# Latent mixers of a two-block transformer: weight columns in blocks of 512 over two pieces, attention values in pairs of heads

## What was changed

A block of the input projection or of the gates is now 512 columns wide. It comes in two pieces, each with four k tiles of the 512 columns, and takes two PSUM banks, one for each token half, that stay claimed over both pieces. The first 608 columns are projected together, in two column halves of 304 for each token half, in four banks, over three pieces of 3, 3 and 2 k tiles. Number and size of the other pieces stay as they were. The neighborhood attention's values are computed for two heads at a time, head by head in turn in the two partition halves, and copied out for both at once; its decay fills move from steps 8 and 9 to 6 and 8. The transposed low-rank gate inputs go to `acc` instead of a bank. The products of the gated attention's states come in another order, with the partition halves in turn. ScalarE's and VectorE's code follows the new order.

The diff, cut to its core:

```diff
@@ -84,8 +84,9 @@
 Z_CQ, Z_CKV, Z_KR, Z_GT = 3104, 3360, 3616, 3680
 Z_IN = Z_GT
 
-Z_TILES = (12, 13, 14, 0, 1, 2, 3, 10, 11, 4, 5, 6, 7, 8, 9)
-Z_W = [min(COLS, Z_IN - i * COLS) for i in Z_TILES]
+WIDE = 512
+Z_HALF = (Z_IN - Z_GL) // 2
+Z_FIRST_KS = ((0, 3), (3, 6), (6, KD))
 
 
 G_FFN, G_MIX, G_FFN1, G_MIX2, G_FFN2 = 0, 32, 48, 64, 80
@@ -110,7 +111,7 @@
 
 FFN_PIECES = [SLOT] * (3 * CHUNKS)
 MIXER_PIECES = [[SLOT] * (6 + 4 + 12 + 8), [KD * w for w in SA_W] + [SLOT] * 4]
-MIXER_PIECES += [[KD * w for w in Z_W[0:6]] + [2 * MLA_H * MLA_QK, SLOT] + [KD * w for w in Z_W[6:]]
+MIXER_PIECES += [[(k1 - k0) * 2 * Z_HALF for k0, k1 in Z_FIRST_KS] + [SLOT] * 2 + [2 * MLA_H * MLA_QK] + [SLOT] * 11
                  + [SLOT] * (3 * (4 + 2) + 4)] * 2
 STAGES = 3 * len(MIXER_PIECES)
 PIECES = [n for m in MIXER_PIECES for n in FFN_PIECES + m + FFN_PIECES]
@@ -166,6 +167,9 @@
         self.uses[b] += 1
         self.filled[b] += not by_piece
         return b
+
+    def skip(self, n):
+        self.next = (self.next + n) % 4
 
 
 class Thread:
...
@@ -1064,9 +1069,48 @@
                     if root and i == 1 and a == 0:
                         root_col_tensor(t)
                 mm.then_inc(piece_done, 1)
-                if root and i == 1:
+                if root and i == 1 and feature_major:
                     root_row_tensor(t)
                 h_waits = None
+
+        def take_pair(t):
+
+            return t.banks.take(), t.banks.take(by_piece=True)
+
+        def claim_pair(t):
+
+            return claim(t), claim(t, by_piece=True)
+
+        def slot_part(s, part, k, w):
+            return parts[part][:, s, 0:k * w].rearrange("p (k c) -> p k c", k=k)
+
+        def load_pair(t, w, c):
+
+            for g in range(2):
+                load(t, cols_of(w, c, WIDE)[:, 4 * g:4 * g + 4, :])
+
+        def pair_tensor(t, pair, g):
+
+            pe = t.e
+            s = arrived(t)
+            for a in range(TT):
+                for k in range(4):
+                    for p, q in PASSES:
+                        mm = pe.matmul(bank_of(pair[a]), hT[:, p, 4 * g + k, a * P:(a + 1) * P],
+                                       slot_part(s, q, 4, WIDE)[:, k, :], start=(g == 0 and k == 0 and p + q == 0),
+                                       stop=(g == 1 and k == 3 and p == 1))
+                if g and a == 0:
+                    mm.then_inc(full[pair[0]], 1)
+            mm.then_inc(piece_done, 1)
+
+        def pair_scalar(t, pair, dst, done, func=ACT.Copy, scale=root_col):
+
+            for a in range(TT):
+                if a == 0:
+                    t.e.wait_ge(full[pair[0]], t.banks.filled[pair[0]])
+                else:
+                    t.e.wait_ge(piece_done, SLOTS + done)
+                t.e.activation(dst[:, a, :], bank_of(pair[a]), func, scale=scale[:, a:a + 1]).then_inc(taken[pair[a]], 1)
 
         def project_scalar(t, dsts, func=ACT.Copy):
 
...
@@ -2291,18 +2334,19 @@
 
 
         def triple_sync(t, l):
-            def load_z(tiles):
-                for i in tiles:
-                    load_cols(t, A["w_in_2"][l], i * COLS, min(COLS, Z_IN - i * COLS))
+            w = A["w_in_2"][l]
 
             def load_gates(n):
-                for i in range(4):
-                    load_cols(t, A["w_in_2"][l], Z_GT + n * D + i * COLS)
-
-            load_z(Z_TILES[0:6])
+                for i in range(2):
+                    load_pair(t, w, Z_GT + n * D + i * WIDE)
+
+            for k0, k1 in Z_FIRST_KS:
+                load(t, cols_of(w, Z_GL, 2 * Z_HALF)[:, k0:k1, :])
+            load_pair(t, w, Z_NQ)
             load_rows(t, A["mla_w_uq_2"][l], 0, MLA_H * MLA_QK)
             load_rows(t, A["mla_w_ukv_2"][l], 0)
-            load_z(Z_TILES[6:])
+            for c in (Z_NK, Z_GR, Z_NV, Z_GQ, Z_GV):
+                load_pair(t, w, c)
             load_gates(0)
             for r in (0, 2):
                 load_rows(t, A["w_br_na_2"][l], r)
...
@@ -2336,18 +2380,12 @@
                 made.append(evicted(t, b))
             return made
 
-        def gate_scalar(t, n):
-
-            act = t.e
-            b = t.banks.take(by_piece=True)
-            next_hi(t)
-            if n in (4, 8):
-                act.wait_ge(gt_free, t.see(gt_free))
-            act.wait_ge(piece_done, through(t))
-            c = n % 4 * COLS
-            for a in range(TT):
-                ins = act.activation(gt[:, a, c:c + COLS], halves(b)[:, a, :], ACT.Tanh, scale=root_half[:, a:a + 1])
-            ins.then_inc(taken[b], 1)
+        def gate_scalar(t, n, pair):
+
+            if n in (2, 4):
+                t.e.wait_ge(gt_free, t.see(gt_free))
+            c = n % 2 * WIDE
+            pair_scalar(t, pair, gt[:, :, c:c + WIDE], t.piece, ACT.Tanh, root_half)
 
         def branch_tensor(t, k0):
 
...
@@ -2420,18 +2458,20 @@
             t.see(acc_taken, 2)
 
 
-        def na_tensor(t, l):
+        def na_tensor(t, l, pair):
             pe = t.e
-            base = NA_H * l
+            base, pairs = NA_H * l, NA_H // 2 * l
             lo = lambda h: 64 * (h % 2)
-            state = {}
 
             def fill(i):
+                nonlocal pair
                 if i == 4:
                     flip_banks(t, lambda k, a: z[:, a, Z_GQ + k * P:Z_GQ + (k + 1) * P], 2)
                     flip_banks(t, lambda k, a: z[:, a, Z_GK + k * P:Z_GK + (k + 1) * P], 2)
-                if i in (8, 9):
-                    d, incl, rest = ((0, C_LE, C_GT), (1, C_GE, C_LT))[i - 8]
+                if i == 6:
+                    t.banks.skip(2)
+                if i in (6, 8):
+                    d, incl, rest = ((0, C_LE, C_GT), (1, C_GE, C_LT))[i // 2 - 3]
                     b = claim(t)
                     for j in range(2):
                         for a in range(TT):
@@ -2443,8 +2483,10 @@
                         mm = pe.matmul(bank[:, b, a * 256:(a + 1) * 256], late(rest, P), gg[:, d, a, :],
                                        start=True, stop=True)
                     mm.then_inc(full[b], 1)
+                if i in (3, 7):
+                    pair = claim_pair(t)
                 if i in NA_PIECES:
-                    project_tensor(t, [COLS])
+                    pair_tensor(t, pair, 1 if i in (1, 5) else 0)
 
             for i in range(NA_H + 3):
                 if i < NA_H and i % 2 == 0:
@@ -2458,6 +2500,18 @@
                             if a:
                                 mm.then_inc(na_score, 1)
                 fill(i)
+                if i >= 4 and i % 2 == 0:
+                    h0 = i - 4
+                    pe.wait_ge(na_flipped, base + h0 + 2)
+                    if h0:
+                        pe.wait_ge(na_lo, pairs + h0 // 2)
+                    for st in range(TT):
+                        for h in (h0, h0 + 1):
+                            r = lo(h)
+                            mm = pe.matmul(acc[r:r + 64, 3, 0:S], z[:, st, Z_NV + h * 64:Z_NV + (h + 1) * 64],
+                                           soft_pT[:, h % 2, st * S:(st + 1) * S], start=(st == 0), stop=(st == TT - 1),
+                                           skip_group_check=True)
+                    mm.then_inc(na_value, 1)
                 h = i - 2
                 if 0 <= h < NA_H:
                     pe.wait_ge(na_norm, base + h + 1)
@@ -2470,36 +2524,28 @@
                             o = st * S + a * P
                             mm = pe.transpose(acc[:, 2, o:o + P], soft[:, h % 3, a, st * P:(st + 1) * P], reverse)
                     mm.then_inc(na_flip, 1)
-                h = i - 3
-                if h >= 0:
-                    pe.wait_ge(na_flipped, base + h + 1)
-                    if h > 1:
-                        pe.wait_ge(na_lo, base + h - 1)
-                    r = lo(h)
-                    for st in range(TT):
-                        mm = pe.matmul(acc[r:r + 64, 3, 0:S], z[:, st, Z_NV + h * 64:Z_NV + (h + 1) * 64],
-                                       soft_pT[:, h % 2, st * S:(st + 1) * S], start=(st == 0), stop=(st == TT - 1),
-                                       skip_group_check=True)
-                    mm.then_inc(na_value, 1)
-            project_tensor(t, [COLS])
-            pe.wait_ge(na_lo, base + NA_H)
+            pair_tensor(t, pair, 1)
+            pe.wait_ge(na_lo, pairs + NA_H // 2)
             branch_tensor(t, 0)
 
         NA_PIECES = (1, 3, 5, 7)
 
-        def na_scalar(t, l):
+        def na_scalar(t, l, pair):
             act = t.e
-            base = NA_H * l
+            base, pairs = NA_H * l, NA_H // 2 * l
             tau = 1.0 / 16.0
 
             def fill(i):
+                nonlocal pair
                 if i == 4:
                     b = filled(t)
                     act.activation(gqT[:, :, :], bank_of(b).rearrange("p (j s) -> p j s", j=2), ACT.Copy,
                                    scale=float(GLA_DK) ** -0.5).then_inc(taken[b], 1)
                     t.banks.take()
-                if i in (8, 9):
-                    d = i - 8
```

(244 more changed lines are left out.)

65 lines of the change are left out of this document (40 added, 25 removed).

## The program it belongs to

```python
h = rms_norm_2(x, mix_norm[l])
z = h @ w_in[l]                      # 1024 x 6752
(na_q, na_k, na_v, gq, gk, gv, gr, gfl, gbl, c_q, c_kv, k_rope, gates) = split_cols_2(z, IN_SPLITS)
# widths: 512 x3, 256, 256, 512, 512, 16, 16, 256, 256, 64, 3 * 1024
y_na = neighborhood_attention(rms(na_q), rms(na_k), na_v, na_rpb[l])          # 8 heads of 64
o_gla = gla_bidirectional(gq, gk, gv, g_f, g_b)                               # 4 heads, gated linear attention
y_gla = rms_norm_2(o_gla, gla_out_norm[l]) * silu(gr)
y_mla = mla_attention(c_q, c_kv, k_rope, ...)                                 # 4 heads
gt = sigmoid(gates.reshape(B, S, 3, D))
mixed = gt[:, :, 0] * (y_na @ w_br_na[l]) + gt[:, :, 1] * (y_gla @ w_br_gla[l]) + gt[:, :, 2] * (y_mla @ w_br_mla[l])
x = x + mixed @ w_out[l]
```

## Baseline

| what | before |
|---|---|
| time, median of 3 runs | 2416.87 us (2415.67 to 2416.99) |
| the profiled execution: its time, its span | 2416.62 us, 2414.8 us |
| TensorE matmul busy | 2390.3 us, 99% of the span |
| VectorE busy | 1782.2 us, 74% |
| ScalarE busy | 1131.0 us, 47% |
| DMA moved | 409.43 MB, mean 170 GB/s |
| chain that ended last, by engine | PE 94%, DVE 4%, ACT 1%, issue 1% |
| chain, its lines of the input projections (L1048) | 16% of the span |
| mean granted TensorE clock | 0.998 |

### Its profile

The page is one execution under the profiler, slowest core; times in us unless marked ns, Lnnn a source line. Parts: engine busy times, 40 slices in busy tenths (PEclk is TensorE's granted clock), DMA queues, the critical chain, the costliest instruction groups (busy, mean ns, idle before and its releaser), DMA issues.

```text
span 2414.8 us, 39931 instructions
## 1 busy us (share of the span) xinstructions
PE 2390.3 (99%) x16752; PEld 2204.8 (91%) x16752; DVE 1782.2 (74%) x2186; ACT 1131.0 (47%) x1317; POOL 74.7 (3%) x106
## 2 busy tenths in 40 slices
PE   8999999999999999999999999999999999999999
PEld 7999899999899978999999988999989999898998
DVE  8778846877877878778776766587787777666876
ACT  5335664433433664334335754433343367544432
POOL 2000000000000000100000000001000000000000
PEclk9999999999999999999999999999999999999999
DMA  6555445555555426655554534456556555344554
GB/s 215 185 182 174 131 132 191 177 190 189 177 192 184 144 70 195 207 190 177 190 190 144 175 107 138 161 189 212 189 177 191 183 159 167 105 140 157 188 180 137
DMA packets 308139, 409.43 MB, mean 170 GB/s; under 512 B 9798, under 2 KB 274464, under 8 KB 308000
## 3 DMA queue, kind: packets, MB, share of 16 engines
q1 hardware_dynamic: 304736, 401.66, 51.8%
q0 software_dynamic: 3072, 5.69, 0.8%
q10 hardware_dynamic: 192, 0.08, 0.0%
HBM read 406.35 MB, written 1.05 MB: 169 GB/s over the span
## 4 chain that ended last, share of the span: by engine, by line
PE 94%; DVE 4%; ACT 1%; issue 1%; DMA 0%; ACTq 0%; DVEq 0%
PE acc L641 25%; PE bank L579 24%; PE bank L1048 16%; PE bank L582 13%; PE acc L2362 2%; PE acc L579 1%; PE bank L605 1%; DVE part_lo L487 1%; PE bank L2886 1%; PE bank L1046 1%; PE bank L598 1%; PE acc L2379 1%; PE acc L2480 1%; DVE conv L1551 1%; PE acc L582 1%; PE bank L2334 1%
## 5 line engine op out<-in xcount | busy, mean ns | idle before, releaser
L480 ACT ACTIVATE part_hi<-raw 128x2048 fp32r<-128x2048 f32 (+1 forms) x382 | 726.9, 1906 | 919.0 <-DMA raw<-in_ffn_w 383.0
L487 DVE TENSOR_TENSOR part_lo<-raw,part_hi 128x2048 fp32r<-128x2048 f32 (+1 forms) x382 | 868.1, 2277 | 235.9 <-ACT part_hi L480 232.6
L579 PE MATMUL bank<-hT,part_hi 128*128 128x512 f32 x2560 | 641.6, 392 | 0.0
L579 PEld LDWEIGHTS bank<-hT,part_hi 128*128 128x128 f32 x2560 | 460.9, 189 | 82.9
L641 PE MATMUL acc<-gated,part_hi 128*128 128x256 f32 x2816 | 519.9, 283 | 0.0
L641 PEld LDWEIGHTS acc<-gated,part_hi 128*128 128x128 f32 x2816 | 445.1, 192 | 0.0
L1048 PE MATMUL bank<-part_hi,hT 128*128 128x256 f32 (+1 forms) x2336 | 437.5, 286 | 0.2
L641 PE MATMUL acc<-gated,part_lo 128*128 128x256 f32 x1408 | 398.5, 283 | 0.0
L1048 PEld LDWEIGHTS bank<-part_hi,hT 128*128 128x128 f32 x2336 | 370.3, 193 | 6.5 <-issue 4.7
L582 PEld LDWEIGHTS bank<-hT,part_lo 128*128 128x128 f32 x2560 | 349.2, 190 | 24.9
L582 PE MATMUL bank<-hT,part_lo 128*128 128x256 f32 x2560 | 356.9, 282 | 0.0
(11 more groups left out here) (470 smaller groups left out, 2207.1 us busy)
## 6 DMA issues: line engine op xcount, KB each, us to landing
raw<-in_ffn_w SPq DMA_DIRECT2D x132, 1024.0 KB, 5.2
raw<-in_w_in SPq DMA_DIRECT2D x52, 1024.0 KB, 5.3
raw<-in_ffn_w_up SPq DMA_DIRECT2D x44, 1024.0 KB, 5.3
raw<-in_ffn_w_down SPq DMA_DIRECT2D x44, 1024.0 KB, 4.9
raw<-in_ffn_w_gate SPq DMA_DIRECT2D x43, 1024.0 KB, 5.3
raw<-in_hy_w_in SPq DMA_DIRECT2D x22, 1024.0 KB, 5.2
raw<-in_hy_w_out SPq DMA_DIRECT2D x8, 1024.0 KB, 4.9
raw<-in_w_out SPq DMA_DIRECT2D x8, 1024.0 KB, 4.9
```

The lines of the kernel that those rows point to most:

```text
L480: t.e.activation(part_hi[:, n % SLOTS, 0:size], raw[:, n % SLOTS, 0:size], ACT.Copy).then_inc(hi_ready, 1)
L487: t.e.tensor_tensor(part_lo[:, n % SLOTS, 0:size], raw[:, n % SLOTS, 0:size], part_hi[:, n % SLOTS, 0:size].bitcast(F32), ALU.subtract).th ...
L579: pe.matmul(b.rearrange("p (h s) -> p h s", h=2), slot_cols(s, 0)[:, k, f * P:(f + 1) * P], hT[:, :, k, :], start=(k == 0), stop=False, sk ...
```

## Measured

The kernel needs nearly the same time, 0.16% less.

The kernel after the change takes 2413.14 us (median of 19 runs, 2410.87 to 2415.98), the kernel before 2416.61 us beside it (19 runs, 2415.63 to 2419.99). The ratio is 0.9984, 95% interval [0.9977, 0.9991]: 0.16% faster, where 0.8% was forecast. The profiled execution took 2411.68 us; its span is 2409.9 us, 4.9 us less than before.

A forecast was written before the change was run, and what follows sets the result against it. TensorE was taken to bound both latent mixers. Per mixer, 12.2 us of work saved less 2.7 us of waits gave net 9.5 us, 19 in all: 2398 us, range 2389 to 2409.

The forecast's parts named there:

- TensorE is the limit: Both latent mixers: TensorE sets the time, busy for 265.57 of 266.58 us in the first; splits, evictions and transfers fit beside it.
- The work that goes away: Each latent mixer: wider blocks, the first 608 columns, paired head values and alternated state products together save 12.2 us.
- The products of the input projections and gates: Per mixer: 512-column blocks save 4.9 us (138.2 to 133.3), the first 608 columns 3.3 us.
- The first 608 columns' 96 products: Input projection: 96 products of 304 columns at about 0.141 us each, 13.5 us instead of 16.8.
- The values of two heads in turn: Neighborhood attention: alternating column halves overlap as two heads' scores did (1.06 us, against 1.93 in a row); four pairs save 3.5 us.
- The state products of the gated attention: Gated attention: alternating these products between the halves may give 0.5 us per mixer.
- The waits: Each mixer: lost cover for copies, a longer gate eviction and slack for new bank waits give back 2.7 us.
- The two PSUM copies near the end of the neighborhood heads: Neighborhood attention: both copies lose the work that hid them, about 0.8 us each.
- The last gate eviction: Before the final values: it grows from 0.84 us to about 1.3 us.
- its way to the slower side: Flips wait behind evictions queued behind ScalarE's weight splits: five waits of 2.6 us per mixer, 2424 us; slower 0.03.

## Afterwards

### Why the prediction was wrong

The prediction said that TensorE is the limit in both latent mixers, that the change takes 12.2 us of its work out of each and gives 2.7 us back in waits, and so a kernel of 2398 us, 2389 to 2409. It took 2413.14 us, 0.9984 [0.9977, 0.9991] of the time before.

**The main cause.** In each mixer a new standstill of TensorE of 5.2 us, and a low clock behind it that cost up to 2 us more, ate most of the gain. It stands before the projection of the gated attention's values. The pair of PSUM banks for that block is claimed ahead of its first product; one of the two holds a flip (a transposed block) of q that VectorE has to copy; VectorE's copy stands behind a low split; and that split needs ScalarE's high split, which ScalarE makes behind its own copies. With nothing changed but VectorE's split moved behind its copies, the standstill was gone and the kernel took 2398.59 us (0.9932 [0.9915, 0.9948]). With VectorE's order left alone and ScalarE made to copy both q banks, the kernel took 2399.95 us. With VectorE's split put ahead of its copies in the kernel before, whose next tile claims one bank that ScalarE empties, TensorE had no such standstill; each mixer was about 1.05 us longer, and the kernel took 2420.48 us beside 2416.32, of which 2.1 us are seen in the mixers and the rest stays open.

**TensorE is the limit: right before the change, less so after it.** Before, it was busy for 262.46 of 263.47 us in the second mixer; after, it was idle for 11.43 of 261.54 us. The sum there is 262.46 - 13.66 (less work, against the 248.80 us of the kernel without the standstill) + 1.31 (low clock) + 11.43 idle = 261.54 us.

**The work that goes away: right, slightly low.** 13.7 us against 12.2. The products of the input projections and gates, 160.17 us busy in the second mixer before, took 149.96 us in the kernel without the standstill (136.09 for the 512-column ones, 13.87 for the first 608 columns), 10.2 us less where 8.2 was forecast. A 512-column product costs 0.227 us in long runs (27.23 us for 120), not the 0.231 taken from the branch products. The first 608 columns' 96 products took 13.7 us (7.78 for 54, 5.95 for 42), where 13.5 was forecast. The values of two heads in turn, written to opposite halves of the partitions, took 1.01 us against 1.06 forecast, where one head alone had taken 1.01 and two in a row 1.93. By the Trainium skill, "TensorE: Matmul & The Clock Gate", section "Part 3: Packing small matmuls — row/col tiling", products whose outputs lie in different column groups of the array run at the same time; the trace agrees, with those 1.01 us for eight records. The state products of the gated attention, put in turn between the two halves in the same way, gained nothing: six records took 0.58 us before and after, where 0.5 us per mixer was forecast, so for them the time does not show the page's rule.

**The waits: the step that failed.** The prediction set down 2.7 us per mixer for all new waits; measured are 11.7 and 10.4 us more idle time of TensorE, and 1.9 and 1.3 us of low clock. The two PSUM copies near the end of the neighborhood heads were right (0.8 and 0.7 us). The last gate eviction was to grow from 0.84 us to 1.3; but 0.84 us was the eviction's own duration on the chain, not a wait of TensorE, and TensorE's wait for the copy behind that eviction is now 1.5 us in the first mixer and 0.3 in the second. Two more waits of about 1.4 us each were not foreseen: evictions that TensorE needed lay behind a high split on ScalarE, which at one of them had first waited 2.3 us for a transfer and at the other had not. With three of these evictions moved ahead of the splits, on top of the cure above, the two waits were gone and the kernel took 2395.37 us, 3.2 us less than with the cure alone. The standstill was missed altogether. The prediction named the kind of wait as its way to the slower side, flips and pairs in need of the same four banks with splits in between, but on ScalarE and not in the sum; it did not follow the new code of all three engines, in which VectorE's next split has moved ahead of its copies while ScalarE's stays behind them.

**A match that is partly luck.** The kernel without the standstill took 2398.59 us, almost the forecast 2398, but its waits do not bear the forecast out: TensorE was still idle for 7.2 and 5.7 us more than before in the two mixers, against the 2.7 set down. The larger saving of work made up a part, and a part came from the slow stretch of about 3.1 us in the first mixer of the kernel before, which this one did not have.

**The low clock.** In the busy view of the kernel after the change the granted clock falls with the standstill and stays at 0.50, which is 1.2 GHz, for 3.6 us of products:

```profile
1368.65:1373.82 5.17, 0.00 (x0) 0.03 (x1) 3.05 (x3) 4.73 (x4) 0.00 (x0) 0.73 0.37 143
1373.82:1377.40 3.58, 3.58 (x9) 2.81 (x10) 3.58 (x4) 0.55 (x1) 0.00 (x0) 0.50 0.00 0
```

The 24 products took 7.62 us there and 5.59 us in the kernel without the standstill, so this stop cost about 7 us and not 5. By the same page of the Trainium skill, section "What's actually happening", an idle TensorE is gated down to half its clock and sustained work brings it back. At this stop the trace agrees, with 0.50 behind 5.17 us without a product. The waits of 0.6 to 1.5 us have no such trail: the granted clock stays at 1.00 behind them.

### What to carry to other kernels

When a block is made to hold two buffers, list for each of them who empties it last and what stands ahead of that step in its engine's queue; one claim ahead of the first product turns a late copy, which cost little while it was waited for after the products, into a stop of TensorE. When the order of one engine's code changes, walk each pair of steps that hand over (high split, low split, copy) through all queues: two engines that place the same split on different sides of their copies can form a convoy, in which each waits behind the other's work. Charge a stop of several microseconds with the slow products behind it as well.

### What the runs showed of the hardware

A product of 256 columns took 0.120 us (28.80 us for 240) and one of 512 columns 0.227 us (27.23 us for 120), less than twice as much, so half the products for the same columns saved 5%. Two heads' float32 values, each with 64 stationary and 256 moving columns and written to opposite halves of the partitions, cost what one head's cost (1.01 us). Three short products of 64 x 64 stationary and 128 moving columns stayed at 0.58 us in both orders that were run.

Short stretches of low clock also appear where TensorE did not stop. The kernel before, in the first latent mixer:

```profile
1298.00:1304.00 6.00, 6.00 (x30) 6.00 (x30) 4.69 (x7) 4.21 (x12) 0.00 (x0) 0.50 0.44 132
```

TensorE was busy from the start of the mixer, the granted clock fell to 0.50 and rose again, and what brought this on stays open. The same 144 products took 19.98 us in this mixer and 16.87 us in the other one of the same execution, a difference of 3.1 us beside 3.5 us for the change's whole effect. So single mixers of two executions can only be compared where the granted clock is alike.
